# Moving low-half subtractions and gate products between VectorE and GpSimd in a two-block transformer kernel

**Profile.** The page is one execution under the profiler, slowest core; times in us unless marked ns, Lnnn a source line. Parts: engine busy times, 40 slices in busy tenths (PEclk is TensorE's granted clock), DMA queues, the critical chain, the costliest instruction groups (busy, mean ns, idle before and its releaser), DMA issues.

```text
span 2136.9 us, 23762 instructions
## 1 busy us (share of the span) xinstructions
PE 2055.3 (96%) x9763; PEld 1696.9 (79%) x9763; DVE 1301.7 (61%) x1645; ACT 838.0 (39%) x1207; POOL 930.8 (44%) x408
## 2 busy tenths in 40 slices
PE   8999989999999999999999999999998999999997
PEld 5777868778888887787888888887887788888886
DVE  7768961743235445564477776446669758777644
ACT  4633564651122224676343333224322244333322
POOL 4253146564444444212444444444667544444443
PEclk9999879999999999999999999999999999999999
DMA  5422112212222221111222222224222312222221
GB/s 194 155 102 82 40 40 99 79 60 99 99 92 85 99 99 67 42 41 60 79 80 98 96 90 91 99 79 167 99 89 99 119 60 92 91 96 97 98 99 40
DMA packets 34416, 191.96 MB, mean 90 GB/s; under 512 B 3887, under 2 KB 4479, under 8 KB 14916
## 3 DMA queue, kind: packets, MB, share of 16 engines
q1 hardware_dynamic: 34308, 190.44, 25.4%
HBM read 176.72 MB, written 13.64 MB: 89 GB/s over the span
## 4 chain that ended last, share of the span: by engine, by line
PE 84%; DVE 10%; ACT 3%; POOL 1%; issue 1%; DMA 0%; SPq 0%; ACTq 0%; DVEq 0%; POOLq 0%
PE ps L140 78%; PE ps L139 5%; DVE ps L175 1%; DVE VG L163 1%; DVE X L163 1%; PE ps L148 1%; DVE X L175 1%; DVE TMP L163 1%; POOL WL L163 1%; DVE SM L184 1%; DVE VG L175 0%; ACT PM L154 0%; DVE HL L175 0%; ACT PA L157 0%; ACT PP L157 0%
## 5 line engine op out<-in xcount | busy, mean ns | idle before, releaser
L163 POOL TENSOR_TENSOR WL<-W,WH 128x2048 fp32r<-128x2048 f32 (+3 forms) x159 | 659.9, 4153 | 945.3 <-ACT WH L156 941.9
L140 PE MATMUL ps<-HH,WL 128*128 128x512 f32 (+1 forms) x1408 | 545.6, 387 | 15.9 <-DVE HL L175 7.9
L140 PE MATMUL ps<-HL,WH 128*128 128x512 f32 (+1 forms) x1408 | 539.1, 383 | 0.0
L140 PE MATMUL ps<-HH,WH 128*128 128x512 f32 (+1 forms) x1408 | 538.8, 383 | 0.0
L156 ACT ACTIVATE WH<-W 128x2048 fp32r<-128x2048 f32 (+2 forms) x148 | 275.2, 1859 | 325.9 <-PE ps L140 325.9
L140 PEld LDWEIGHTS ps<-HH,WL 128*128 128x128 f32 x1408 | 265.5, 189 | 74.3 <-DVE HL L175 9.8
L140 PEld LDWEIGHTS ps<-HH,WH 128*128 128x128 f32 x1408 | 265.4, 189 | 51.9
L140 PEld LDWEIGHTS ps<-HL,WH 128*128 128x128 f32 x1408 | 265.7, 189 | 50.4 <-issue 0.2
L163 DVE TENSOR_TENSOR MRL<-MID,MRH 128x512 fp32r<-128x512 f32 x76 | 177.4, 2366 | 162.3 <-ACT MRH L156 162.3
L140 PE MATMUL ps<-MRH,WL 128*128 128x512 f32 x608 | 238.1, 392 | 3.3 <-ACT PAD L156 2.2
L140 PE MATMUL ps<-MRH,WH 128*128 128x512 f32 x608 | 236.7, 389 | 0.0
(11 more groups left out here) (359 smaller groups left out, 3305.3 us busy)
## 6 DMA issues: line engine op xcount, KB each, us to landing
W<-in_up SPq DMA_DIRECT2D x44, 1024.0 KB, 4.8
W<-in_down SPq DMA_DIRECT2D x22, 1024.0 KB, 4.8
W<-in_w_up SPq DMA_DIRECT2D x16, 1024.0 KB, 4.8
W<-in_w_down SPq DMA_DIRECT2D x16, 1024.0 KB, 4.8
W<-in_hy_in SPq DMA_DIRECT2D x12, 1024.0 KB, 4.8
kd<-STG SPq DMA_DIRECT2D x36, 256.0 KB, 2.0
KB<-kd SPq DMA_DIRECT2D x8, 1024.0 KB, 5.4
W<-in_win_ag SPq DMA_DIRECT2D x4, 1024.0 KB, 5.0
```

The lines of the kernel that those rows point to most:

```text
L140: return self.eng.matmul(out, lhs, rhs, start=start, stop=stop)
L163: return QUIET if self.eng is None else self.eng.tensor_tensor(out, a, b, op)
```

**Starting point.**

| what | value |
|---|---|
| time, median of 3 runs | 2143.75 us (2138.71 to 2143.83) |
| profiled execution, its own time | 2138.71 us |
| span of the profile | 2136.9 us |
| PE busy | 2055.3 us (96%), mean granted clock 0.986 |
| DVE busy | 1301.7 us (61%) |
| POOL busy | 930.8 us (44%) |
| ACT busy | 838.0 us (39%) |
| chain that ended last | PE 84%, DVE 10%, ACT 3%, POOL 1% |

**Task.**

```python
def first_block(...):
    ...
    h = rms_norm(x, norm_mlp_pre[l])
    y = squared_relu_mlp(h, w_up[l], w_down[l])
    x = x + rms_norm(y, norm_mlp_post[l])

def mla_mixer(x, cos, sin, w_in, ...):
    h = x @ w_in
    ...

def hyena_mixer(x, w_in, ...):
    ...
    for o, gate in enumerate((g1, g2)):
        k_f = jnp.fft.rfft(two_sided_kernel(filt[:, o, 0], filt[:, o, 1]), n=n, axis=0)
        z_f = jnp.fft.rfft(z, n=n, axis=1)
        y = jnp.fft.irfft(z_f * k_f, n=n, axis=1)[:, :length]
        z = gate.astype(jnp.float32) * (y + d_bias[o].astype(jnp.float32) * z)
    return z.astype(x.dtype) @ w_o
```

**Modification.** The change has three parts. The third chunk of w_up leaves `PIECES`, so that POOL subtracts it in one instruction. The low halves of the first two mla_in chunks go from DVE to POOL; the second of them is done in four pieces, the last of which waits for DVE's first HL slice. In the second Hyena gate, DVE keeps the products of slices 0, 3 and 7 and POOL makes the other five; DVE makes all of HYL, where POOL made slices 0 to 5.

```diff
--- before.py
+++ after.py
@@ -71,12 +71,10 @@
 THIRD = {CH["w_mv"][1]: (64, 72), CH["w_mq"][0]: (32, 40), CH["w_up"][1]: (72, 80), CH["mla_in"][1]: (48, 80),
          CH["mla_o"][-1] + 2: (60, 68), CH["hy_o"][-1] + 2: (60, 68), CH["down2_0"][-1] + 2: (76, 84)}
 
-PIECES = {CH["w_up"][2], CH["w_mq"][1], CH["w_mo"][0], CH["hy_o"][0], *THIRD}
+PIECES = {CH["w_mq"][1], CH["w_mo"][0], CH["hy_o"][0], *THIRD}
 
 SHARED = {n for n in range(1, len(CHUNKS)) if CHUNKS[n - 1][2] < 1000 or CHUNKS[n][:2] == ("hy_o", 1)}
 SHARED |= {*CH["dft_i"], CH["w_out"][0]}
-
-LOW_ON_DVE = {*CH["mla_in"][0:2]}
 
 
 GROUPS = [[(m, c) for m in range(4) for c in range(2)],
@@ -443,7 +441,7 @@
 
         def gated_here(o, m):
 
-            return o == 1 or m % 2 == 0
+            return m in (0, 3, 7) if o else m % 2 == 0
 
         def filter_sum(sgn, o, c):
 
@@ -1896,13 +1894,6 @@
                 dve.wait_ge(*at("w_high", n))
                 dve.low(WL[s][:, h:cols], W32[s][:, h:cols], WH[s][:, h:cols]).then_inc(*up(w_low2, ("w_low2", n)))
 
-            def whole_low(n):
-
-                cols = CHUNKS[n][2]
-                dve.wait_ge(*at("w_high", n))
-                dve.low(place(n)[1][:, 0:cols], W32[n % 2][:, 0:cols], place(n)[0][:, 0:cols]).then_inc(
-                    *up(w_low2, ("w_low", n)))
-
             def low(dst, src, hi, name, *names):
 
                 dve.wait_ge(*at(*name, "hi"))
@@ -2330,8 +2321,6 @@
                     down_low("dn", n - 27)
             for k in range(3, 32):
                 down_low("dn", k)
-            for n in CH["mla_in"][0:2]:
-                whole_low(n)
             post(3, Y3, "g_mlp_post", None)
 
 
@@ -2706,6 +2695,8 @@
                             *out(("z2", o, m)))
                     if o == 0 and m >= 3:
                         z_low(1, m - 3)
+                    if o == 1 and m >= 2:
+                        hy_low(m - 2)
                 if o == 0:
                     z_low(1, 5)
             hy_low(6)
@@ -2728,13 +2719,13 @@
                 while done[0] <= min(n, len(CHUNKS) - 1):
                     i = done[0]
                     done[0] += 1
-                    if i in LOW_ON_DVE:
-                        continue
                     cols, s = CHUNKS[i][2] // (2 if i in SHARED else 1), i % 2
                     pool.wait_ge(*at("w_high", i))
                     step = 512 if i in PIECES else cols
                     for q in range(0, cols, step):
                         p = slice(q, q + step)
+                        if i == CH["mla_in"][1] and q + step == cols:
+                            pool.wait_ge(*at("hn", 3, 0))
                         ins = pool.low(place(i)[1][:, p], W32[s][:, p], place(i)[0][:, p])
                     ins.then_inc(*up(w_low, ("w_low", i)))
 
@@ -2899,12 +2890,6 @@
                 pool.tt(tm[:, 0:256], a, b, ALU.add)
                 pool.tt(tm[:, 256:512], a, b, ALU.subtract).then_inc(*out(("zs", o, j)))
 
-            def hy_low(k):
-                pool.wait_ge(*at("hz", k, "hi1"))
-                pool.low(HYL[:, k, 0:256], VG[0][:, k, 0:256], HYH[:, k, 0:256])
-                pool.wait_ge(*at("hz", k, "hi2"))
-                pool.low(HYL[:, k, 256:512], VG[0][:, k, 511:255:-1], HYH[:, k, 256:512]).then_inc(*out(("hz", k)))
-
             for c, n in enumerate(CH["hy_in"]):
                 weights(n + 1)
                 for i in (2 * c, 2 * c + 1):
@@ -2934,8 +2919,6 @@
                             *out(("z2", o, m)))
                     if o == 0:
                         z_turn(1, m, "z2", 0, m)
-                    elif m < 6:
-                        hy_low(m)
             for n, (start, end) in zip(CH["hy_o"], ((0, -1), (0, 0), (1, 4), (5, 7))):
                 weights(n + 1)
                 deep(2, start, end)
```

**Outcome.** The kernel now needs 0.51% more time.

The changed kernel takes 2152.42 us (median of 5 runs, 2149.94 to 2155.55) beside 2142.92 us for the kernel before in the same measurement: a ratio of 1.0051, with a 95% interval of 1.0033 to 1.0069 (the two medians alone stand 0.44% apart). It is slower by about half a per cent, and outside the range that was given.

What follows compares the result with a forecast made beforehand. TensorE was taken to rest never for long, so only waits of a GEMM's first matmuls for low halves count. The terms +2.3 + 0.3 - 0.8 gave about +1.8 us, hence 2145 us, between 2140 and 2150.

Steps and rivals of the forecast that it cites:

- The step that failed first: Third w_up chunk: one subtraction for four shortens Pool's work from 5.46 to about 4.6 us, worth 0 to the kernel.
- The step that failed second: Second Hyena gate: DVE gives away five gates, takes six low-half pairs, ends about 0.9 us sooner; 0.5 to 1.0 us gained.
- POOL's late residual additions: End of first block: Pool's residual adds for slices 2 to 7 begin 2.3 us later, nearly all reaching the end.
- DVE's own steps: First mla_in matmuls: DVE's steps for slices 0 and 1, 0.69 us with Pool idle, run beside Pool; at most some tenths.
- a factor of 1.5: Slower case: moved mla_in subtractions stretch beside DVE by the gate's 1.5 times, so Pool's adds begin 5 us late or more.
- The slower outcome that the prediction named: Over 0.3% slower, about 2151 us, from stretched mla_in subtractions and waiting Hyena low halves; chance of slower 0.07.
- Its other half: Second Hyena gate, slower case: low halves, now waiting for Pool's gates, lose another 2 us.

**Why the prediction was wrong.**

**The cause of the slowdown.** In all three places POOL now runs an instruction with two SBUF inputs beside a DVE instruction with two SBUF inputs (or a cast) that TensorE soon waits for, and one of the two stands still until the other has ended. The instruction held longest is an addition on DVE, 4.97 us where it takes 0.69 alone. With only the third w_up chunk merged into one subtraction the kernel took 0.20% longer (interval 0.09 to 0.31%), with only the mla_in low halves on POOL 0.08% (-0.01 to 0.18%), with only the gate divided anew 0.12% (0.02 to 0.22%). The first is the largest, and it is settled best: when the merged subtraction was begun only after DVE's adds, the loss was gone (ratio 0.9997, interval 0.9987 to 1.0007). For the other two no run took the overlap away; there the hold is read from the traces.

**The step that failed first: merging the w_up subtractions was priced at 0.** The reason given, that TensorE waits for no POOL result there, was true and did not matter. DVE was adding up squares at that time, and TensorE needs their sum. Beside the four pieces of before, 1.27 to 1.74 us each, the longest of the seven adds took 1.69 us; beside one instruction of 4.57 us it took 4.97. The adds ended late, TensorE waited 1.8 us, and behind this wait its granted clock fell to a mean of 0.86 from 481 to 493 us, which is part of the stretch at 1.2 GHz instead of 2.4. In that place the trace lost 3.7 us.

**The step that failed second: the gate was to bring 0.5 to 1.0 us.** The sum took DVE's gate products, which go to POOL, at the 1.02 us that they last beside POOL, but a pair of HYL subtractions, which come to DVE, at the 0.71 us that it lasts with POOL idle. But the gate products that moved to POOL run just then, 1.38 us each, and a pair took 1.82 us beside one. DVE needed 3.18 us for a slice instead of about 2.5, and in this place the trace lost 2.5 us.

**What came near its number by another path: the mla_in low halves.** The prediction saw that POOL's program order puts them between its adds of squares and the residual. It expected +2.3 us from POOL's late residual additions and some tenths, +0.3, from DVE's own steps. The trace lost 1.7 us there, and 1.8 us with this part alone. POOL's additions did begin 2.0 us late; its adds of squares took 6.74 us in place of 7.22, now that no subtraction of DVE ran into the first of them. But the chain that ended last runs through DVE's work on slices 0 and 1, which need no addition of POOL. There DVE's cast took 1.32 us instead of 0.43, its low half of slice 0 took 1.64 instead of 0.69, and that of slice 1 took 1.54 instead of 1.32: 2.1 us, the whole delay. So the step that was given some tenths carried the loss, and that the sum came near was luck. What POOL's late start would cost without these holds was not tried.

**How the rows were misread.** The trace of before had the sign: the same product on DVE took 0.69 us alone and 1.02 beside POOL. It was taken for a factor of 1.5, as if the two shared a rate. It is a hold: what a DVE instruction loses depends on how much of POOL's instruction is left when it starts, so it grows with the length of POOL's instruction and not with its own. The trace of before shows this for the same product, begun at 1686.92, beside this row of POOL:

```profile
1685.97 1.43 POOL L163 TENSOR_TENSOR HYL<-VG,HYH 128x256 fp32r<-128x256 f32 x2 [1.08 <-ACT HYH L156]
```

POOL ended at 1687.40, and the product 0.54 us later.

The slower outcome that the prediction named, about 2151 us, lies near the measured 2152.4, but only half of it happened. It had POOL's residual additions 5 us late or more because the moved subtractions stretch by 1.5; they were 2.0 us late, and the subtractions took 10.2 us where 10.1 were expected. Its other half, 2 us lost at the Hyena low halves, came true in size (2.5 us), but DVE never stood idle for a gate of POOL there; it was held. The largest loss, at the merged w_up subtraction, is not in it.

The Trainium skill, "SBUF — State Buffer", section "Who interferes with whom", says that a DVE instruction with two SBUF inputs contends with a GpSimd instruction that reads SBUF, and that a cast can contend too, in DVE's 2-port modes. By the same section a DVE instruction with at most one SBUF input, outside those modes, does not contend. Its section "SBUF: two separate sides" calls this an exclusive lock for the whole instruction and not a split of bandwidth. The traces agree: 4.97 us for an add beside a POOL instruction of 4.57, 1.32 us for a cast of 0.43, and an unchanged 0.74 us for the gate's step with its second tensor in PSUM. By this rule the second and third part of the change could have been seen to lose time, and the first to cost up to one POOL instruction.

Of the 9.9 us between the two profiled spans, about 2 belong to none of the three parts: two falls of the granted clock behind the MLA block cost 2.9 us, and the trace was 0.9 us ahead before the first changed instruction. The three parts alone sum to 0.40%, inside the interval of the whole.

**What to carry to other kernels.**

Before an instruction is merged on GpSimd, or moved between it and VectorE, look at what the other engine runs at that moment: if both read two SBUF tiles, add the rest of the other's instruction to the critical one, not a percentage. Short pieces on GpSimd were worth their overhead here (four took 4.96 us with VectorE idle and 5.46 beside its adds, one long instruction 4.57), since VectorE worked on the path beside them; the long piece cost nothing where a wait kept it clear. The VectorE step that reads one of its two tensors from PSUM lost nothing beside GpSimd here (0.74 us, 0.73 alone).

**What the runs showed that was not expected.**

Four pieces of 512 columns and one instruction of 2048 do the same subtraction, yet the longest of DVE's adds beside them differs by 1.69 against 4.97 us: between pieces DVE gets its turn. A wait of TensorE of 1.8 us was paid nearly twice, since in both traces with it, and in none of the four without it, the clock was granted in part at the lower level behind it: from the norm's sum to the first up result 7.74 us passed, not 6.11.
